# Cross-attention through products of its weights with the keys and values

### Which function is being tuned?

```python
def cross_attention(xn, memn, w_q, w_kv, w_o):
    q = (xn @ w_q).reshape(bsz, seq, X_HEADS, X_HEAD_DIM)   # 4 heads of 256
    kv = memn @ w_kv                                        # 256 memory tokens
    k = kv[..., :D_MODEL].reshape(bsz, MEM_LEN, X_HEADS, X_HEAD_DIM)
    v = kv[..., D_MODEL:].reshape(bsz, MEM_LEN, X_HEADS, X_HEAD_DIM)
    s = jnp.einsum('bshd,bmhd->bhsm', q, k).astype(jnp.float32) * (X_HEAD_DIM ** -0.5)
    p = jax.nn.softmax(s, axis=-1)
    o = jnp.einsum('bhsm,bmhd->bshd', p.astype(v.dtype), v).reshape(bsz, seq, D_MODEL)
    return o @ w_o
# one layer: h += mixed @ w_mix_out;  h += cross_attention(rms_norm(h), rms_norm(mem), ...);  h += mlp(rms_norm(h))
```

### Which lines change?

Per layer and head, `wq` times the head's keys (1024 by 256) and the head's values times `wo` (256 by 1024) are made once. The scores are then the normed hidden state times the first product, with all 8 channel chunks as contraction, and the output is the scaled exponentials of all heads times the second product. q and the weighted values are no longer made. The keys are made between the groups of the second half of the mix projection, so the norm of the memory moves from between chunks 2 and 3 of the mix projection's second half to behind chunk 5 of its first half, and ScalarE squares the memory ahead of the hidden state's tiles. The products lie where self-attention's v and the convolution's output were, and the column of ones beside v is set again in each layer. The exponentials go to `bA`, where VectorE scales them in place. The order of weight uses follows (164 a layer in place of 180). The core of the diff:

```diff
+XWORK = [[("wq", 1)], [("wq", 2), ("v", 0)], [("wq", 3), ("v", 1), ("wo", 0)], [("v", 2), ("wo", 1)],
+         [("v", 3), ("wo", 2)], [("wo", 3)], [], []]
+
+
...
-    stage("mix", [(24 + c, tiles) for tiles in HALVES for c in range(8)])
-    stage("x", [(32 + 3 * c + i, HALVES[0] if i == 0 else (0,)) for c in range(8) for i in range(3)])
-    stage("xb", [(32 + 3 * c, HALVES[1]) for c in range(8)])
-    stage("xo", [(56 + c, tiles) for tiles in HALVES for c in range(8)])
+    stage("mix", [(24 + c, HALVES[0]) for c in range(8)])
+
+    stage("mixb", [use for c in range(8) for use in ((24 + c, HALVES[1]), (33 + 3 * c, (0,)))] + [(32 + 3 * c, (0,)) for c in (0, 1)])
+    for j, of in enumerate(XWORK):
+        stage("x%d" % j, [(32 + 3 * c if what == "wq" else 34 + 3 * c if what == "v" else 56 + c, (0,)) for what, hh in of for c in (2 * hh, 2 * hh + 1)])
...
+    def qk_at(kk, hh):
+        return bV[:].rearrange("p b c -> p (b c)")[:, kk * 1024 + hh * MEM:kk * 1024 + (hh + 1) * MEM]
+
+    def vo_at(hh, mt):
+        return bC[:].rearrange("p b c -> p (b c)")[:, (2 * hh + mt) * 1024:(2 * hh + mt + 1) * 1024]
+
...
+        def keys(L, c):
+
+            g = use(L, "mixb", 2 * c + 1)
+            if c == 0:
+                pe.wait_ge(*normed.at(((L, "mem"), 0)))
+            group(g, 0, lambda k, t: memn(k), (copied, (g, 0)), n=MEM)
+
+        def weights_by(L, what, hh, g):
+
+
+            if what == "v":
+                for c in range(2):
+                    group(g + c, 0, lambda k, t: memn(k), (copied, (g + c, 0)), n=MEM)
+                return
+            for c in range(2):
+                pe.wait_ge(*d_w[(g + c) % NSLOT].at(g + c))
+            if what == "wq":
+                pe.wait_ge(*copied.at((use(L, "mixb", 4 * hh + 3), 0)))
+                for kk in range(0, KC, 2):
+                    b = next_bank((g, kk), (copied, (g, kk)))
+                    for j in range(2):
+                        for c in range(2):
+                            m = e.matmul(ps[b][:, j * MEM:(j + 1) * MEM], lhsT=wb[(g + c) % NSLOT][:, kk + j, :], rhs=key_at(2 * hh + c),
+                                         start=(c == 0), stop=(c == 1))
+                    if kk == KC - 2:
+                        m.then_inc(*mm.tick((g, kk)))
+                    else:
+                        m.then_inc(*mm.tick((g, kk)))
+                return
+            j, n = [(j, n) for j in range(8) for w, h, n in xwork(j) if (w, h) == ("v", hh)][0]
+            pe.wait_ge(*copied.at((use(L, "x%d" % j, n + 1), 0)))
+            for mt in range(2):
+                for side in range(2):
+                    b = next_bank((g, mt, side), (added, (g, mt, side)))
+                    for c in range(2):
+                        m = e.matmul(ps[b][:, 0:TC], lhsT=value_at(2 * hh + c)[:, mt * 128:(mt + 1) * 128],
+                                     rhs=wb[(g + c) % NSLOT][:, 4 * side:4 * side + 4, :].rearrange("p k c -> p (k c)"), start=(c == 0), stop=(c == 1))
+                    m.then_inc(*mm.tick((g, mt, side)))
+
...
-            def project(c8, half, t):
-                g = use(L, "x", 3 * c8) if half == 0 else use(L, "xb", c8)
-                return group_steps(g, t, tile_of(bX), (copied, (g, t)))
-
-            for c8 in range(8):
-                for t in HALVES[0]:
-                    if c8 == 0:
-                        pe.wait_ge(*normed.at(((L, 1), t)))
-                    for _ in project(c8, 0, t):
-                        pass
-                if c8 == 0:
-                    norms((L, 1), 1)
-                    pe.wait_ge(*normed.at(((L, "mem"), 0)))
-                g = use(L, "x", 3 * c8 + 1)
-                group(g, 0, lambda k, t: memn(k), (copied, (g, 0)), n=MEM)
-                g += 1
-                b = next_bank((g, 0), (copied, (g, 0)))
-                pe.wait_ge(*d_w[g % NSLOT].at(g))
-                for mt in range(2):
-                    for k in range(KC):
-                        m = e.matmul(ps[b][:, mt * 128:(mt + 1) * 128], lhsT=memn(k)[:, mt * 128:(mt + 1) * 128],
-                                     rhs=wb[g % NSLOT][:, k, :], start=(k == 0), stop=(k == KC - 1))
-                m.then_inc(*mm.tick((g, 0)))
-
             share((5, 6, 7))
-
-            def fill():
-                for c in range(8):
-                    for t in HALVES[1]:
-                        if c == 0:
-                            pe.wait_ge(*normed.at(((L, 1), t)))
-                        yield from project(c, 1, t)
-                for c in range(8):
-                    for t in HALVES[0]:
-                        g = use(L, "xo", c)
-                        if c == 0:
-                            pe.wait_ge(*scaled.at((*L, 6 + t, 1)))
-                        yield from group_steps(g, t, tile_of(bX), (added, (g, t)))
 
             def scores(n):
                 half, hh, t = XSTEPS[n]
-                c8 = 2 * hh + 1
-                pe.wait_ge(*copied.at((use(L, "x", 3 * c8) if half == 0 else use(L, "xb", c8), t)))
                 for mt in range(2):
-                    take(mt, (expd, (*L, "x", n)))
-                    for dc in range(2):
-                        m = e.matmul(ps[mt][:, 0:TC], lhsT=bC[:, 0, (2 * hh + dc) * MEM + mt * 128:(2 * hh + dc) * MEM + (mt + 1) * 128],
-                                     rhs=tile(bA, 2 * hh + dc, t), start=(dc == 0), stop=(dc == 1))
+                    b = 2 * (n % 2) + mt
+                    take(b, (expd, (*L, "x", n)))
+                    for k in range(KC):
+                        m = e.matmul(ps[b][:, 0:TC], lhsT=qk_at(k, hh)[:, mt * 128:(mt + 1) * 128], rhs=tile(bX, k, t), start=(k == 0), stop=(k == KC - 1))
                 m.then_inc(*xmade.tick((*L, n, "s")))
 
-            more = fill()
-            pe.wait_ge(*copied.at((use(L, "xb", 0) - 1, 0)))
-            scores(0)
-            for n in range(len(XSTEPS)):
+            def sums(n):
                 half, hh, t = XSTEPS[n]
-                if half == 0:
-                    for _ in range(16):
-                        next(more)
-                if n + 1 < len(XSTEPS):
-                    scores(n + 1)
                 pe.wait_ge(*expd.at((*L, "x", n)))
                 take(4, (xrec, (*L, n, "ln")))
                 for mt in range(2):
-                    m = e.matmul(ps[4][:, 0:TC], lhsT=ones1[:], rhs=E[n % 2][:, mt * TC:(mt + 1) * TC], start=(mt == 0), stop=(mt == 1))
+                    m = e.matmul(ps[4][:, 0:TC], lhsT=ones1[:], rhs=tile(bA, 2 * hh + mt, t), start=(mt == 0), stop=(mt == 1))
                 m.then_inc(*xmade.tick((*L, n, "z")))
-                for dvc in range(2):
-                    take(2 + dvc, (scaled, (*L, n, dvc)))
-                    for mt in range(2):
-                        m = e.matmul(ps[2 + dvc][:, 0:TC], lhsT=bC[:, 1, mt * 1024 + hh * 256 + dvc * 128:mt * 1024 + hh * 256 + (dvc + 1) * 128],
-                                     rhs=E[n % 2][:, mt * TC:(mt + 1) * TC], start=(mt == 0), stop=(mt == 1))
-                    m.then_inc(*xmade.tick((*L, n, "o", dvc)))
-                if half == 1:
-                    for _ in range(16):
-                        next(more)
+
+            for j in range(8):
+                half, hh = j // 4, j % 4
+                for what, h2, n in xwork(j):
+                    weights_by(L, what, h2, use(L, "x%d" % j, n))
+                if half == 0:
+                    first = use(L, "mixb", 16) if hh == 0 else use(L, "x%d" % (hh - 1), 0)
+                    pe.wait_ge(*copied.at((first, KC - 2)))
+                for i in range(2):
+                    n = 2 * j + i
+                    if hh == 0:
+                        pe.wait_ge(*normed.at(((L, 1), XSTEPS[n][2])))
+                    scores(n)
+                    if n:
+                        sums(n - 1)
+                if j == 0:
+                    norms((L, 1), 1)
+            share((5, 6, 7, 0, 1, 2, 3))
+
+            def out(half, after={}):
+                for c in range(8):
+                    for t in HALVES[half]:
+                        if c == 0:
+                            pe.wait_ge(*scaled.at((*L, 8 * half + 6 + t % 2)))
+                            if half == 0:
+                                pe.wait_ge(*added.at((use(L, "x5", 0), 1, 1)))
+                        b = next_bank(("xo", L, c, t), (added, ("xo", L, c, t)))
+                        for k in range(KC):
+                            m = e.matmul(ps[b][:, 0:TC], lhsT=vo_at(k // 2, k % 2)[:, c * 128:(c + 1) * 128], rhs=tile(bA, k, t), start=(k == 0), stop=(k == KC - 1))
+                        m.then_inc(*mm.tick(("xo", L, c, t)))
+                    if half == 0 and c == 0:
+                        sums(15)
+                        ring[0].append(4)
+                    for more in after.get(c, ()):
+                        more()
+
+            out(0)
+            out(1, after={1: (lambda: norms((L, 2), 0),)})
             share(range(8))
...
```

(166 more changed lines are left out.)

### What does the profiler show before the change?

The page is one execution under the profiler, slowest core; times in us unless marked ns, Lnnn a source line. Parts: engine busy times, 40 slices in busy tenths (PEclk is TensorE's granted clock), DMA queues, the critical chain, the costliest instruction groups (busy, mean ns, idle before and its releaser), DMA issues.

```text
span 4204.5 us, 70448 instructions; the slowest of 8 cores (4192.3 to 4204.5 us)
## 1 busy us (share of the span) xinstructions
PE 4024.3 (96%) x25056; PEld 1970.1 (47%) x25056; DVE 2034.5 (48%) x4084; ACT 1676.5 (40%) x2675; POOL 380.5 (9%) x724
## 2 busy tenths in 40 slices
PE   4799999999999999999978999999999999999998
PEld 2444544444554554444435455444445444544443
DVE  4655435344655434544455553444446545253335
ACT  3276453111346644111344664511123565441113
POOL 0000111000100011100100001110011000110000
PEclk8899999999999999999989999999999999999999
DMA  5311544222421363322382126342234213543224
GB/s 127 46 25 26 91 64 66 38 38 40 69 43 26 51 93 56 56 41 42 56 194 44 23 32 109 52 58 38 40 49 67 32 25 62 86 63 45 39 38 118
DMA packets 162051, 242.46 MB, mean 58 GB/s; under 512 B 50864, under 2 KB 51504, under 8 KB 161200
## 3 DMA queue, kind: packets, MB, share of 16 engines
q0 software_dynamic: 103680, 188.79, 31.0%
q1 hardware_dynamic: 58032, 49.16, 4.3%
HBM read 401.46 MB, written 16.78 MB: 99 GB/s over the span
## 4 chain that ended last, share of the span: by engine, by line
PE 90%; DVE 5%; issue 2%; DMA 2%; ACT 1%; SPq 0%; DVEq 0%; ACTq 0%; POOLq 0%
PE pp L357 69%; PE pp L480 7%; PE pp L463 4%; PE pp L417 2%; PE pp L370 2%; PE pp L467 1%; PE pp L568 1%; PE pp L546 1%; DVE bX L840 1%; DMA hT<-xT 1%; PE pp L520 1%; PE pp L563 1%; DMA outT<-hT 1%; PE pp L403 1%; DVE bA L925 0%
## 5 line engine op out<-in xcount | busy, mean ns | idle before, releaser
L357 PE MATMUL pp<-bX,wb 128*128 128x512 bf16 x8704 | 2009.9, 380 | 0.2 <-DMA wb<-wst 0.2
L357 PEld LDWEIGHTS pp<-bX,wb 128*128 128x128 bf16 x8704 | 826.4, 98 | 923.5 <-issue 30.9
L357 PE MATMUL pp<-bA,wb 128*128 128x512 bf16 x4608 | 1024.2, 379 | 0.0
L872 DVE TENSOR_TENSOR hT<-pp,hT 128x512 f32<-128x512 f32 x768 | 526.9, 690 | 643.9 <-PE pp L357 643.0
L788 ACT ACTIVATE tFs<-pp 128x512 f32<-128x512 f32 x512 | 305.3, 597 | 1207.2 <-PE pp L357 1177.7
L327 POOL DMA_DIRECT2D wb<-wst x720 | 380.3, 528 | 3782.6 <-PE pp L357 3463.8
L357 PEld LDWEIGHTS pp<-bA,wb 128*128 128x128 bf16 x4608 | 449.4, 98 | 535.3 <-issue 2.2
L734 ACT ACTIVATE E<-pp 128x1024 bf16<-128x1024 f32 (+1 forms) x576 | 555.0, 975 | 305.5 <-PE pp L480 292.0
L1067 DVE TENSOR_TENSOR bA<-tFs 128x512 bf16<-128x512 f32 x512 | 353.7, 691 | 513.3 <-ACT tFs L788 513.3
L480 PE MATMUL pp<-bV,E 128*128 128x129 bf16 x4352 | 346.8, 221 | 23.5 <-DVE O L964 21.1
L480 PEld LDWEIGHTS pp<-bV,E 128*128 128x128 bf16 x4352 | 258.2, 98 | 147.5 <-issue 137.8
(11 more groups left out here) (81 smaller groups left out, 2118.7 us busy)
## 6 DMA issues: line engine op xcount, KB each, us to landing
wb<-wst POOLq DMA_DIRECT2D x720, 256.0 KB, 3.8
hT<-xT SPq DMA_DIRECT2D x64, 256.0 KB, 9.9
outT<-hT SPq DMA_DIRECT2D x64, 256.0 KB, 4.5
U<-memT SPq DMA_DIRECT2D x4, 1024.0 KB, 6.6
U<-pos SPq DMA_DIRECT2D x8, 256.0 KB, 4.4
bA<-obw SPq DMA_TRANSPOSE x128, 2.3
tFs<-lamg SPq DMA_DIRECT2D x1, 384.0 KB, 5.6
gsub<-lamg SPq DMA_DIRECT2D x4, 64.0 KB, 7.8
```

Source lines behind the costliest of these rows:

```text
L357: m = e.matmul(ps[b][:, 0:n], lhsT=wb[g % NSLOT][:, k, :], rhs=act_of(k, t), start=(k == 0), stop=(k == KC - 1))
L872: e.tensor_tensor(out=tile(hT, c, t), in0=ps[bank_of((g, t))][:, 0:TC], in1=tile(hT, c, t), op=ALU.add).then_inc(*added.tick((g, t)))
```

### How long did it take before?

| what | value |
|---|---|
| time, median of 3 runs (lowest) | 4209.53 us (4206.32) |
| the profiled execution: its time, span of its slowest core | 4205.58 us, 4204.5 us |
| TensorE matmul busy | 4024.3 us, 96% of the span, 25056 matmuls |
| VectorE busy, ScalarE busy | 2034.5 us (48%), 1676.5 us (40%) |
| chain that ended last | TensorE 90%, VectorE 5%, issue 2%, DMA 2%, ScalarE 1% |
| weight chunks loaded | 720 of 256 KB, 3.8 us from issue to landing |
| memory loads | 4 of 1024 KB, 6.6 us from issue to landing |
| VectorE: a 512-token add from PSUM; one step of a norm | 0.69 us; 0.744 us |

### Did it help?

The kernel now needs 0.83% more time.

| | before | after |
|---|---|---|
| time, median of 4 | 4209.39 us | 4243.55 us |
| ratio, 95% interval | 1 | 1.0083 (1.006 to 1.0106) |
| profiled execution: time; span of its slowest core | 4205.58; 4204.5 us | 4242.36; 4241.3 us |
| TensorE matmuls; busy | 25056; 4024.3 us | 24672; 3995.2 us |
| span less TensorE busy | 180.2 us | 246.1 us |

What follows compares the result with a forecast made beforehand. TensorE was taken to bound the stretch where the change acts. 4209 - 50 (saving) + 34 (memory wait) + 16 (clock) + 20 (second wait) = 4229; less 5 us of old waits, 4224 us, between 4180 and 4262.

Steps and rivals of the forecast that it cites:

- The saving: Cross-attention's matmuls on TensorE: fewer matmuls, less the new products with wq and wo, save 12.4 us a layer, 50 in all.
- The wait for the memory: Mix projection, behind chunk 5 of its first half: TensorE stands at the memory's norm about 8.5 us a layer, 34 in all.
- The clock: After the pause at the memory's norm TensorE's clock drops, costing 4 us a layer, 16 in all.
- The second wait: Products with wo: four banks over a ring of three wait for VectorE behind norm steps, 5 us a layer, 20 in all.

Runs made afterwards that it cites:

- both edits: The changed kernel with the memory's norm and the keys moved later and VectorE's scaling and norm steps reordered around the evictions: 4163.54 and 4164.15 us.

### Why was the prediction right, and where it was off?

**The main cause.** The change saves about 50 us of matmuls, and new waits of TensorE with the slower clock behind them take about 89 us (65.9 us more of idling, and 22.9 us more of busy time than the same matmuls take without the two main waits). The largest is the memory's norm: it was moved to a point where the memory isn't loaded yet. That move made alone in the kernel before cost 39 us (ratio 1.0092); moving it later in the changed kernel brought back 38. The other large part is the wait for VectorE to empty the banks of the products with wo: with VectorE's work in another order 29 us came back, and with both edits the kernel took 4164 us, 42 less than the kernel before.

**The saving: right.** The prediction took 128 matmuls of 512 tokens less in each of four passes at 0.216 us, less the two products, and came to 50 us. With both waits removed the kernel's TensorE was busy 3972.3 us against 4024.3 before, 52 less, and the kernel took 4164 us against 4206. So the new products together cost no more than their counts say.

**The wait for the memory: right in place and size.** It was read from two starts: the memory is requested about 1 us before the group ahead of its norm ends, and then has to land (6.6 us there, 7.1 in the changed kernel) and to be squared (2.5 us). Predicted were 34 us; measured 28.0 us of waiting, and four norms of 2.5 us in place of 1.0, together 34.

**The clock: right in sum, and in part by luck.** 16 us were predicted, as the price of the pause for the memory; for a clock after the second wait nothing was set down. The changed kernel's busy time lies 22.9 us above that of the same matmuls without the two waits, 6 of them the slow norms, so some 17 us are left for the clock. But 10.0 of them went when only VectorE's order was changed: the scores behind the products with wo fell from 238.2 to 230.8 us. In the stretch of 10 us behind the last of these waits the clock was 0.83, and 16 matmuls of the scores took 5.30 us there, where they take 3.62 at the full clock. Some 7 us are left for the memory's wait, and putting that wait alone into the kernel before added only some 2 us beside the slow norms. So the term was sized right by the sum of two places, and for its own place it was at least twice too large.

**The second wait: too small, and right in half of its mechanism.** The prediction gave 20 us to the four banks per product with wo that VectorE evicts behind its norm steps. It measured 27.6 us, in 16 waits of up to 3.3 us, so all four products of a pass wait. Norm steps stand ahead of two of the four, with 3.6 us of the 6.9 us per pass. The other 3.3 us come where no step is left: VectorE's program has the scaling of exponentials ahead of the evictions, which the prediction did not count, and it stands idle there for 2.66 us until ScalarE has made the reciprocals. Another order of VectorE's work alone brought the kernel from 1.0083 to 1.0015.

**What the sum left out.** The products with wq wait 10.4 us for ScalarE's evictions from a ring of banks, as those with wo do for VectorE's, and the first keys wait 3.5 us for the scaled memory. Neither was a term of the sum. With the 7.6 us of the second wait they are 21.5 us, and the miss was 19.5 (4224 predicted, 4243.5 measured). The forecast for the change as a whole was 15 us slower and it measured 34, more than double: it is a small difference of large terms, and each of these, taken as a total, was hit better than their sum. The range of 82 us held because the largest terms, the saving and the wait for the memory, were each read from starts and counts; it would have been nearly centred had every eviction of the new products been counted and not VectorE's alone.

### What carries over to other kernels?

Fewer matmuls are worth their pace only if the new order keeps TensorE fed: after moving a group earlier, compare the start of the transfer that it depends on with the end of the group now ahead of it. A short product that writes a PSUM bank every 0.43 to 0.52 us outruns an engine that evicts in 0.6 to 0.7 us. Leave the evicting engine nothing else in front, above all nothing that itself waits for a third engine; that was worth some 29 us here. Banks for the whole burst should do as well, which no run here tried. A wait costs more than its length once the clock falls after it: the 27.6 us of waits for VectorE had 10.0 us of slower matmuls behind them.

### What did the runs show of the hardware?

The wait for VectorE of 3.3 us at 555 us left the clock at 1.00 in the windows there, while a later stretch with 2.7 us of idling in 10, at 580 to 590 us, was granted 0.83 (0.91 in its first half and 0.75 in its second, though TensorE was busy throughout the second). So the longer wait left the clock up and the shorter one was followed by a lower clock: the length of one wait alone didn't tell whether it fell.

The two edits brought back 41 and 35 us in their profiled executions (4242.4 to 4201.2 and to 4207.5) and 79 together, so the two kinds of wait add up in full. Neither hid the other; they lie in different stages of the same pass.
